# Delta rule's preparation: both triangular solves in one pass of doubled operations, gates ahead of constants, corners early into four buffers

### Which function is being tuned?

```
lower = where(tri_strict, einsum("bhnid,bhnjd->bhnij", k_beta, k) * decay, 0)
a_mat = eye(64) + lower
sol   = triangular_solve(a_mat, [v_beta, k_beta * exp(g)], lower=True, unit_diagonal=True)
attn_intra = einsum("bhnid,bhnjd->bhnij", q, k) * decay
q_dec = q * exp(g)
```

### What was edited?

Both directions of a group are solved in one pass: `solve(grp)` is called twice and not four times. L and `tmp` are twice as large, R is gone: the matrices are made in place, in `gd.xd`, which GpSimd clears once both have been transposed into L. Every operation of the 31 steps covers both directions. After the loop M1 is written first, then the backward matrix is copied to L, and both are transposed back into `gd.xd`. `queries` and `values` of pairs 0 and 1 stay behind `solve(0)`, and the old `solve(1)` behind them is gone. Each group has a beta buffer of its own, and the loads of beta wait for no solve.

Gates ahead of constants: SyncE loads `reset` ahead of the four row blocks, VectorE masks the bias after the gates and clears G after the tokens' scalars. Corners: there are four buffers G; the two new ones are AT of pair 0's buffer, which GpSimd clears after `blocks(2)`; ScalarE writes the four corners of a group ahead of its wait for the inverses.

```diff
+        L, tmp = s.sb("L", [P, 2, B, B]), s.sb("tmp", [P, 512])
+        R = lambda grp: [gd.xd[1 - d][:, 2 * grp:2 * grp + 2, :, :]... for d in range(2)]
+        G += [AT[0][:, d, :, :]... for d in range(2)]
...
                 def betas(k):                                   # SyncE
-                    if k >= 2:
-                        sp.wait_ge(s["solved"], k - 1)
...
                 sp.dma_start(x[:, :], rows_of(G_GATE)).then_inc(s["gates"], 16)
+                sp.dma_start(reset[top, :], gd.a["reset"][top, :]).then_inc(s["reset"], 16)
                 for p in range(PAIRS):
                     sp.dma_start(sq[p][:, :], rows_of(G_K + p)).then_inc(s[f"row_in{p}"], 16)
-                sp.dma_start(reset[top, :], gd.a["reset"][top, :]).then_inc(s["reset"], 16)
...
                 def join(grp):                                  # ScalarE
+                    if grp == 0:
+                        act.wait_ge(s["zero"], 4)
+                        act.wait_ge(s["zero_g"], 2)
+                    for u in range(4 * grp, 4 * grp + 4):
+                        corners(u)         # for u >= 4: wait_ge(s["z_mm"], u - 3)
                     act.wait_ge(s["xt"], 2 * grp + 2)
-                    act.wait_ge(s["zero"], 4)
                     (copies of gd.xd into M2)
                     u0 = 4 * grp
-                    corners(u0)
-                    corners(u0 + 1)
                     middle(u0)
                     middle(u0 + 1)
                     last(u0)
-                    corners(u0 + 2)
                     last(u0 + 1)
-                    corners(u0 + 3)
                     middle(u0 + 2)
...
-                for k in range(4):                              # GpSimd
-                    blank(k)
+                def blank(grp):
+                    for d, m in enumerate(R(grp)):
+                        pool.wait_ge(s["taken"], 2 * grp + 2)
+                        pool.memset(m, 0.0).then_inc(s["cleared"], 1)
+                blank(0)
+                pool.wait_ge(s["diag"], 24)
+                pool.wait_ge(s["corner"], 12)
+                for m in G[2:]:
+                    pool.memset(m, 0.0).then_inc(s["zero_g"], 1)
+                blank(1)
...
                     def one(u):                                 # TensorE
                         pe.wait_ge(s["gbd"], 4 * u + 4)
+                        if u % 4 >= 2:
+                            pe.wait_ge(s["pbd"], 4 * u - 4)
...
+                def solve(grp):                                 # VectorE
+                    fwd, back = R(grp)
+                    both = L[:, :, :, :]
+                    dve.wait_ge(s["diag"], 16 * grp + 16)
+                    dve.transpose(L[:, 1, :, :], turned(gd.xd[0][:, pairs, :, :])).then_inc(s["taken"], 1)
+                    dve.transpose(flip(L[:, 0, :, :]), turned(gd.xd[1][:, pairs, :, :])).then_inc(s["taken"], 1)
+                    for d in range(2):
+                        dve.wait_ge(s["taken"], 2 * grp + d + 1)
+                        dve.wait_ge(s[f"b_in{2 * grp + d}"], 128)
+                        tt(L[:, 1 - d, :, :], L[:, 1 - d, :, :], beta[grp][:, 1 - d, :]..., ALU.mult)
+                    dve.wait_ge(s["cleared"], 2 * grp + 2)
+                    (two linked copies of beta to the diagonals of back and fwd)
+                    dve.wait_ge(s["lower"], 2 * grp + 2)
+                    rr = pair_of(grp)
                     for j in range(B - 1):
                         n, m = B - 1 - j, j + 1
-                        t = tmp[:, 0:n * m]...
-                        link(tt(t, L[:, j + 1:B, j:j + 1]..., R[:, j:j + 1, 0:m]..., ALU.mult))
-                        ins = tt(R[:, j + 1:B, 0:m], R[:, j + 1:B, 0:m], t, ALU.subtract)
+                        t = tmp[:, 0:2 * n * m]...
+                        link(tt(t, both[:, :, j + 1:B, j:j + 1]..., rr[:, :, j:j + 1, 0:m]..., ALU.mult))
+                        ins = tt(rr[:, :, j + 1:B, 0:m], rr[:, :, j + 1:B, 0:m], t, ALU.subtract)
                         link(ins, s["solved"] if j == B - 2 else None)
+                    if grp:
+                        dve.wait_ge(s["z_mm"], 4)
+                    dve.transpose(turned(M1[:, :, :, :]), flip(fwd)).then_inc(s["m1"], 1)
+                    dve.wait_ge(s["m1"], 3 * grp + 1)
+                    for hh in range(2):
+                        dve.transpose(turned(M1[hi_of(hh), :, :, :]), back[hi_of(hh), :, :]).then_inc(s["m1"], 1)
+                    link(dve.tensor_copy(L[:, 0, :, :], back))
+                    dve.transpose(turned(gd.xd[0][:, pairs, :, :]), fwd).then_inc(s["xt"], 1)
+                    dve.wait_ge(s["xt"], 2 * grp + 1)
+                    dve.transpose(turned(gd.xd[1][:, pairs, :, :]), flip(L[:, 0, :, :])).then_inc(s["xt"], 1)
...
                 dve.memset(low[:, :], EPS).then_inc(s["zero"], 1)
-                (wait for const, bias masked, both G cleared)
                 dve.wait_ge(s["gates"], 16)
...
                 tt(x[bottom, :], x[bottom, :], lk[bottom, :], ALU.mult).then_inc(s["betas"], 1)
+                (wait for const, bias masked)
...
                 tt(sc(3), sc(0), sc(2), ALU.add).then_inc(s["arg"], 1)
+                (both G cleared)
                 dve.wait_ge(s["beta_out"], 64)
                 scores(0)
                 scores(1)
                 solve(0)
                 for p in range(2):
                     queries(p)
                 for p in range(2):
                     values(p)
-                solve(1)
...
-                solve(2)
-                solve(3)
+                solve(1)
```

More of the change, by code:

```diff
@@ L2712, in gdn_prepare @@
                "corner", "taken", "lower", "cleared", "solved", "xt", "m1", "m2", "gbd", "p_mm", "pbd", "z_mm", "z",
-               "own")
+               "own", "zero_g")
     with stage(nc, "gp", *[f"{n}{p}" for n in loads for p in range(PAIRS)],
@@ L2719, in gdn_prepare @@
         bias, low = s.sb("bias", [P, 2, CH]), s.sb("eps", [P, 1])
-        beta = [s.sb(f"beta{b}", [P, B]) for b in range(2)]
+        beta = [s.sb(f"beta{b}", [P, 2, B]) for b in range(2)]
         ea = s.sb("ea", [GATE_ROWS, 1])
@@ L2723, in gdn_prepare @@
         sel = s.sb("sel", [P, PAIRS, GATE_ROWS])
-        L, R = (s.sb(n, [P, B, B]) for n in ("L", "R"))
-        tmp = s.sb("tmp", [P, 256])
+        L, tmp = s.sb("L", [P, 2, B, B]), s.sb("tmp", [P, 512])
+        R = lambda grp: [gd.xd[1 - d][:, 2 * grp:2 * grp + 2, :, :].rearrange("p a c i -> p (a c i)")
+                         .rearrange("p (i j) -> p i j", i=B) for d in range(2)]
         G = [s.sb(f"G{b}", [P, HALF, P]) for b in range(2)]
+        G += [AT[0][:, d, :, :].rearrange("p c t -> p (c t)").rearrange("p (c e) -> p c e", c=HALF) for d in range(2)]
         M1, M2 = (s.sb(n, [P, 2, NCH, B]) for n in ("M1", "M2"))
@@ L2888, in join @@
                         copy(M2[lo_of(hh), :, :, :], gd.xd[1][lo_of(hh), 2 * grp:2 * grp + 2, :, :], "m2")
[L2890 to L2896, removed]
                     def middle(u):
@@ L3048, in two @@
                             x = moving(M2, p, HALF * h + c)
-                            mm = pe.matmul(dots[:, HALF * h + c, 0:x.shape[1]], G[h][:, c, :], x, start=True, stop=True)
+                            mm = pe.matmul(dots[:, HALF * h + c, 0:x.shape[1]], G[u % 4][:, c, :], x, start=True, stop=True)
                         mm.then_inc(s["z_mm"], 1)
@@ L3132, in solve @@
                     flip = lambda y: y.rearrange("p i j -> p j i")
[L3133 to L3140, removed]
@@ L3145, in solve @@
+                    for d, m in enumerate((back, fwd)):
+                        link(dve.tensor_copy(m.rearrange("p i j -> p (i j)")[:, 0:B * B:B + 1], beta[grp][:, d, :]))
+                    dve.wait_ge(s["lower"], 2 * grp + 2)
+                    rr = pair_of(grp)
                     for j in range(B - 1):
                         n, m = B - 1 - j, j + 1
-                        t = tmp[:, 0:n * m].rearrange("p (n m) -> p n m", n=n)
-                        link(tt(t, L[:, j + 1:B, j:j + 1].broadcast_to([P, n, m]),
-                                R[:, j:j + 1, 0:m].broadcast_to([P, n, m]), ALU.mult))
@@ L3150, in solve @@
-                        ins = tt(R[:, j + 1:B, 0:m], R[:, j + 1:B, 0:m], t, ALU.subtract)
+                        t = tmp[:, 0:2 * n * m].rearrange("p (d n m) -> p d n m", d=2, n=n)
+                        link(tt(t, both[:, :, j + 1:B, j:j + 1].broadcast_to([P, 2, n, m]),
+                                rr[:, :, j:j + 1, 0:m].broadcast_to([P, 2, n, m]), ALU.mult))
+                        ins = tt(rr[:, :, j + 1:B, 0:m], rr[:, :, j + 1:B, 0:m], t, ALU.subtract)
                         link(ins, s["solved"] if j == B - 2 else None)
-                    dve.transpose(turned(gd.xd[d][:, pairs, :, :]), mat if d == 0 else flip(mat)).then_inc(s["xt"], 1)
@@ L3201, in _ @@
                 tt(sc(3), sc(0), sc(2), ALU.add).then_inc(s["arg"], 1)
+                for b in range(2):
```

(1 more changed line is left out.)

40 lines of the change are left out of this document (18 added, 22 removed).

### Where does the old version spend its time?

The page is one execution under the profiler, slowest core; times in us unless marked ns, Lnnn a source line. Parts: engine busy times, 40 slices in busy tenths (PEclk is TensorE's granted clock), DMA queues, the critical chain, the costliest instruction groups (busy, mean ns, idle before and its releaser), DMA issues. The chain is left out here.

```text
span 4844.9 us, 49348 instructions
## 1 busy us (share of the span) xinstructions
PE 4039.5 (83%) x18974; PEld 3335.6 (69%) x18974; DVE 2086.4 (43%) x2146; ACT 1118.8 (23%) x1341; POOL 947.4 (20%) x676
## 2 busy tenths in 40 slices
PE   7874999999899967657999999799329538999997
PEld 6862788888677767545788888677228416888885
DVE  2576354245435544543332314641683233542442
ACT  2403200000312242333111112310444352100011
POOL 2111222222222211002122222121203102222222
PEclk9986999999999986878999999899669769999998
DMA  3210111111133322422111111132532311111111
GB/s 119 88 47 9 44 48 48 48 48 48 39 139 125 102 51 55 140 74 71 43 48 48 48 48 45 51 131 83 127 74 76 134 45 47 48 48 48 48 48 56
DMA packets 453407, 324.95 MB, mean 67 GB/s; under 512 B 100532, under 2 KB 421556, under 8 KB 453272
## 3 DMA queue, kind: packets, MB, share of 16 engines
q1 hardware_dynamic: 442616, 284.25, 20.1%
q10 hardware_dynamic: 10656, 38.93, 2.0%
HBM read 247.84 MB, written 75.28 MB: 67 GB/s over the span
## 5 line engine op out<-in xcount | busy, mean ns | idle before, releaser
L166 POOL TENSOR_TENSOR c_wlo<-c_raw,c_whi 128x1024 fp32r<-128x1024 f32 (+1 forms) x292 | 744.8, 2551 | 2738.2 <-ACT c_whi L161 2738.2
L161 ACT ACTIVATE c_whi<-c_raw 128x1024 fp32r<-128x1024 f32 (+1 forms) x292 | 307.7, 1054 | 2204.1 <-PE ff_acc L195 1540.2
L193 PE MATMUL ff_acc<-c_hi,c_whi 128*128 128x512 f32 x1728 | 675.0, 391 | 0.0
L194 PE MATMUL ff_acc<-c_lo,c_whi 128*128 128x512 f32 x1728 | 672.5, 389 | 0.0
L195 PE MATMUL ff_acc<-c_hi,c_wlo 128*128 128x512 f32 x1728 | 672.2, 389 | 0.0
L194 PE MATMUL ff_acc<-ulo,c_whi 128*128 128x512 f32 x1376 | 543.5, 395 | 0.0
L193 PE MATMUL ff_acc<-uhi,c_whi 128*128 128x512 f32 x1376 | 541.8, 394 | 0.0
L195 PE MATMUL ff_acc<-uhi,c_wlo 128*128 128x512 f32 x1376 | 539.6, 392 | 0.0
L193 PE MATMUL in_acc<-c_hi,c_whi 128*128 128x512 f32 x928 | 370.2, 399 | 30.5 <-POOL c_wlo L166 30.5
L193 PEld LDWEIGHTS ff_acc<-c_hi,c_whi 128*128 128x128 f32 x1728 | 324.8, 188 | 68.8 <-issue 1.5
L194 PEld LDWEIGHTS ff_acc<-c_lo,c_whi 128*128 128x128 f32 x1728 | 324.6, 188 | 68.8 <-issue 1.5
(11 more groups left out here) (576 smaller groups left out, 5778.7 us busy)
## 6 DMA issues: line engine op xcount, KB each, us to landing
c_raw<-in_w_in SPq DMA_DIRECT2D x74, 512.0 KB, 4.1
c_raw<-in_w_ff SPq DMA_DIRECT2D x64, 512.0 KB, 4.0
proj<-c_tot ACTq DMA_DIRECT2D x58, 512.0 KB, 2.7
c_raw<-in_w_gu SPq DMA_DIRECT2D x44, 512.0 KB, 3.9
c_raw<-in_w_mlp_up SPq DMA_DIRECT2D x32, 512.0 KB, 4.1
c_raw<-in_w_mlp_down SPq DMA_DIRECT2D x32, 512.0 KB, 3.9
c_raw<-in_w_out SPq DMA_DIRECT2D x24, 512.0 KB, 4.0
proj<-c_tot ACTq DMA_DIRECT2D x16, 520.0 KB, 2.7
```

The costliest lines, as they stand in the source:

```text
L161: act.activation(s.whi[b][:, 0:kt, :], s.raw[b][:, 0:kt, :], ACT.Copy).then_inc(s.hi[b], 1)
L166: pool.tensor_tensor(s.wlo[b][:, 0:kt, :], s.raw[b][:, 0:kt, :], s.whi[b][:, 0:kt, :].bitcast(F32), ALU.subtract).then_inc(s.lo[b], 1)
L193: pe.matmul(out, s.whi[b][:, k, :], x_hi, start=(k == 0), stop=False)
L194: pe.matmul(out, s.whi[b][:, k, :], x_lo, start=False, stop=False)
```

### What were the times without the change?

| | us |
|---|---|
| median of 3 runs | 4845.33 |
| lowest and highest | 4843.02, 4847.66 |
| profiled execution, its time | 4846.69 |
| its span, first to last instruction | 4844.9 |
| the preparation in it, from 3391.0 to 3649.4 | 258.4 |
| VectorE busy in these 258.4 | 175.8 |
| ScalarE, TensorE, GpSimd busy in them | 112.6, 90.7, 27.8 |

### Faster or slower?

Change in run time: +0.23%.

The changed kernel takes 4858.59 us (median of 16 runs, 4852.38 to 4865.91), the kernel before 4847.66 in as many runs taken with them (4843.02 to 4851.0). The ratio is 1.0023, with a 95% interval from 1.0015 to 1.0031: 10.9 us slower, where 11.5 were forecast. The profiled execution has a span of 4858.8 us, 13.9 more than before. Of these 1.5 lie ahead of the preparation and 2.4 behind it, where no instruction differs; 10.05 are the preparation's own: from VectorE's first instruction in it to its first in `gdn_scan` it was 262.46 us and is 272.51.

What follows compares the result with a forecast made beforehand. VectorE looks busiest in the preparation, but the transfers behind `queries` set its time. Terms 21.2 - 7.3 - 1.75 - 0.6 + 0 gave 11.5 us slower, 4856.8 us against a median of 4845.33; range 4844 to 4866.

Steps and rivals of the forecast that it cites:

- to the first solve: Preparation, gates ahead of constants: up to 1.4 us earlier start ends in another wait, taken as 0.
- first solve, to `queries`: VectorE, first group: both directions precede queries, 51.5 us instead of 30.3, so 21.2 us later.
- `queries` to `ramps(2)`: SyncE's transfers after queries: 40.3 us, all moved later, length unchanged; allowed 4 us shorter or 2 longer.
- second group, to the end of the last transpose: VectorE, second doubled solve: 51.7 us instead of 59.0, 7.3 less.
- from there to TensorE: Last transpose to TensorE's last join: corners written early, 4.5 us instead of 6.2, 1.75 less.
- last join, to `gdn_scan`: TensorE busy 17.38 of 18.30 us, so early corners give at most 0.9; 0.6 taken.
- The price of the doubled loop: VectorE's 62 loop operations with twice the elements: 12.0 + 22.7 = 34.7 us, where two loops had 46.8.
- The wait that grew: VectorE ahead of ramps(2): 34.8 us of new idle, since the second direction no longer fills the transfers' time.
- The rival by which VectorE's work decides: Preparation: the solve, not the transfers, sets the time; 23.3 us faster, 4822 us; chance 0.11.
- The cover of the first group's join: ScalarE done with corners, M2 and join by 3617, VectorE asks at 3628: 11 us of cover.
- the chain: Transfers in SyncE's queue from the first store of QD to ramps(2): 40.3 us, not shorter for starting later.
- the line at 0.2%: Whole time: measurement tells 0.2% (9.7 us) from no change; line between slower and same at 4855.0 us.

Runs made afterwards that it cites:

- queries first: Changed kernel with VectorE's queries of pairs 0 and 1 moved ahead of the first doubled solve: 4821.95 us, 0.9939 of the kernel before; run again, 4820.63 us.
- the order alone: Kernel before, single solves, with solve(1) moved directly behind solve(0), ahead of queries: 4876.49 us, 1.0055.
- the other tail: Changed kernel, queries ahead of solve, transposes back interleaved with M1's writes, M2 copied in two halves: 4813.96 us, 0.9937; run again, 4817.32 us.

### Why the prediction held, step by step

In the profiled executions, each term as forecast and as it came:

| step | forecast | measured |
|---|---|---|
| to the first solve | 0 (-1.4 to 0) | +0.25 |
| first solve, to `queries` | +21.2 | 51.68 - 30.26 = +21.4 |
| `queries` to `ramps(2)` | 0 (-4 to +2) | 40.61 - 41.56 = -0.95 |
| `ramps(2)` to the second group's solve | 0 | 32.36 - 32.47 = -0.1 |
| second group, to the end of the last transpose | -7.3 | 51.73 - 59.02 = -7.3 |
| from there to TensorE | -1.75 | 4.42 - 6.23 = -1.8 |
| last join, to `gdn_scan` | -0.6 | 20.95 - 22.41 = -1.5 |
| sum | +11.5 | +10.05 |

**The price of the doubled loop.** Forecast 34.7 us. The loop runs from the copies of beta, which end near 3469.8, to 3504.62: 34.8. The groups of VectorE's operations by form in the changed kernel show why:

```profile
L3156 DVE TENSOR_TENSOR flat<-flat,gp_tmp 128x510 f32<-128x510 f32 x4 | 2.8, 692 | 0.1
L3154 DVE TENSOR_TENSOR gp_tmp<-gp_L,flat 128x510 f32<-128x510 f32 x4 | 2.8, 691 | 0.1
...
L3154 DVE TENSOR_TENSOR gp_tmp<-gp_L,flat 128x62 f32<-128x62 f32 x4 | 1.0, 240 | 0.1
...
L3164 DVE COPY gp_L<-flat 128x1024 f32<-128x1024 f32 x2 | 1.4, 694 | 0.1
```

510 elements in a pattern with one more dimension take 691 ns, where 512 in a plainer one took 685; the longer pattern costs about 0.01 us an operation. Short rows cost something only at their shortest: 62 elements in rows of one took 0.26 us (3469.81, first step), 62 in rows of 31 took 0.22 (3504.10, last step), and 120 elements took 0.28 in rows of two and in rows of 30. The copy took 0.69, at its lower bound. GpSimd's clearing of both matrices was 1.84 us at 3467.28, under the products with beta, and cost nothing.

**The wait that grew.** 33.76 us of idle were measured, 34.8 forecast. That the transfers set it, and not VectorE's amount of work, is shown by three runs that agree: with queries first the idle is gone, and with it 37.9 us; with the order alone, and no operation doubled, 35.08 us of idle appear; with only the two loads of v moved, it falls to 14.93. The rival by which VectorE's work decides would have had the changed kernel 23.3 us faster than the kernel before. That gain appears only with the transfers started ahead of the solve: there the preparation is 27.9 us shorter than before, 4.5 of them because the queries fill idle time, and 23.3 without them. (That its median, 4821.95, meets the rival's 4822 is chance, as it contains the 4.5.) The Trainium skill's rule to keep the count of chained operations down (VectorE: DVE Perf Modes, Rules for kernel authors) is borne out at 18.7 of the 21.1 us once the order is right; the rest is the corners'. In the change's own order the price of lateness is larger.

**The second solve and the joins.** The second group came as forecast to 0.1 us. The cover of the first group's join, forecast as 11 us, held: TensorE's last product of it ended at 3616.2, 13 us ahead of M1's write at 3629.18, and ScalarE had even the second group's corners done at 3623.7. The last join gained 1.5 where at most 0.9 had been allowed. Its first product makes 0.55 of that: 5.83 us to the start of the second before, 5.28 after. The clock was at 0.50 for its first 4.6 us before and 3.3 after, and this was not in the bounds. The three products behind it make the other 0.9 (11.95 us before, 11.04 after, at 1.00 in both). That this is the bound itself is partly chance. The bound was TensorE's idle in a window up to 3649.40, and the last product ended at 3648.94, so only 0.4 of it was idle between products; the other 0.5 is in the time of the products, which were closer together once their corners were there.

**The gates.** The result of this step was right and the reason incomplete. The sum with the logarithm was forecast to start up to 1.4 us earlier. In the changed kernel it starts 14.5 us into the preparation instead of 14.8. ScalarE now waited for two of the row blocks that `reset` had been put ahead of, and its logarithm came 1.0 us later, 13.3 us into the preparation. With the order undone it starts at 12.1 again, as before (12.3). ScalarE and VectorE in the changed kernel:

```profile
3402.03 1.06 ACT L2934 ACTIVATE gp_M<-gp_M 128x1024 f32<-128x1024 f32 x1 [0.24 <-DMA gp_M<-proj]
3403.54 1.06 ACT L2934 ACTIVATE gp_M<-gp_M 128x1024 f32<-128x1024 f32 x1 [0.45 <-DMA gp_M<-proj]
...
3407.07 1.22 DVE L3175 TENSOR_TENSOR gp_AT<-gp_AT,gp_E 64x1024 f32<-64x1024 f32 x1 [8.72 <-ACT gp_E L2936]
...
3413.92 1.11 ACT L2939 ACTIVATE gp_QD<-gp_dots,gp_eps 64x1024 f32<-64x1024 f32 x1 [6.96 <-PE gp_dots L3068]
3415.14 1.22 DVE L3184 SCALAR_TENSOR_TENSOR gp_AT<-gp_QD 64x1024 f32<-64x1024 f32 x1 [0.55 <-ACT gp_QD L2939]
```

I had called that delay free because it stands under the same wait; the logarithm stood ahead of that wait. What follows waits for the sums anyway (0.55 us of new idle at 3415.14), so the gain does not reach the first solve, which starts 0.25 us later than before.

**What was off.** The terms that missed are small: the chain was 0.95 us shorter than forecast and the last join 0.9 shorter, against 0.25 and 0.2 too long ahead of them. One sign named in advance failed as it was worded: the first solve was to start within 1 us of 3461.6 and started at 3463.35, since the whole stage began 1.5 us later. Counted from the stage's start it is 0.25 us late.

**Whole time.** The medians differ by 10.9 us and the preparations by 10.05; the difference is within what runs of one kernel scatter, so that the whole time came nearer to the 11.5 than the stage did is luck. The ratio, 1.0023, lies just above the line at 0.2%, and its interval reaches across it, as the forecast's own range did.

### What carries over to other kernels?

Before work on an engine is merged into larger pieces, look at what is queued behind the piece, on this engine and on the queue that it releases. Here the first of two solves released 40 us of transfers, and the second ran beside them. Merging the two saved 11 us of VectorE's time in that group, but the transfers started 21 us later and VectorE stood idle for 34 us in place of 2. Start the transfers first, where the engine idles anyway, and the same merge, with the early corners, gives 21 us. An engine that is busy in nearly the whole of a stretch need not set its length: here 2.04 us of waiting at its end were the sign of it.

### What did the runs show of the hardware?

TensorE's granted clock did not rise at the same moment in joins that begin with the same 32 products. Behind 23 to 41 us without a product it stayed at 0.50 (1.2 GHz) for the first 3.3 us in the changed kernel, 4.6 in the kernel before, 4.9 with the other tail and 6.1 with the gates' order undone, and then went to 1.00 (2.4 GHz). The first group of 32 products took 5.3 us (to the start of the second) at the earliest rise and 6.6 with the gates' order undone, so this alone moves the end of the stage by up to 1.3 us from one execution to the next. From the first store of QD to the ramps it took 39.4 to 40.8 us in the five profiles in which the ramps wait for that chain and v is in its old place, with the first store between 3493.10 and 3526.90; in that time of the changed kernel the DMA engines moved 9.46 MB. With queries first the same row of transfers, counted up to the exponentials of pair 2, took 40.4 to 42.2 us in five profiles, against 38.3 to 39.7 in those five.
